# A modulation matrix summed on VectorE and ScalarE instead of TensorE, and an attention table built later

**Profile.** One profiled execution on the slowest core, in us unless ns is written; L12 is line 12 of the kernel. 1 busy time (PEld: TensorE's weight loads), 2 busy tenths in 40 slices (PEclk: granted clock), 3 DMA queues, 4 the chain that ended last, 5 costly groups with the idle time before them and its releaser, 6 DMA issues.

```text
span 2015.7 us, 28031 instructions
## 1 busy us (share of the span) xinstructions
PE 1915.7 (95%) x10572; PEld 1178.9 (58%) x10573; DVE 886.9 (44%) x1400; ACT 722.0 (36%) x1190; POOL 587.7 (29%) x624
## 2 busy tenths in 40 slices
PE   5997999989999999999999989999999999999998
PEld 3975333323333333333333279888888898898887
DVE  2646211212111212111222166658797575577983
ACT  3552111111111111111111156655665456646662
POOL 2321544433424443254534304000332030001340
PEclk8998999999999999999999989999999999999999
DMA  9999899998998999999999955445456464563553
GB/s 356 321 378 404 345 422 422 422 422 355 421 422 330 422 422 422 358 419 422 422 422 422 415 175 197 145 155 190 157 188 209 153 201 136 166 209 127 190 198 112
DMA packets 186557, 608.39 MB, mean 302 GB/s; under 512 B 10504, under 2 KB 115236, under 8 KB 133512
## 3 DMA queue, kind: packets, MB, share of 16 engines
q1 hardware_dynamic: 180976, 585.14, 75.6%
q0 software_dynamic: 5280, 22.00, 3.1%
q10 hardware_dynamic: 224, 0.19, 0.0%
HBM read 606.22 MB, written 9.26 MB: 305 GB/s over the span
## 4 chain that ended last, share of the span: by engine, by line
PE 71%; DMA 18%; DVE 5%; ACT 2%; SPq 2%; issue 1%; POOL 0%; DVEq 0%
PE bank L931 21%; PE bank L1318 15%; PE bank L969 11%; PE bank L1343 8%; DMA ring<-in_w_down 7%; PE bank L971 5%; DMA ring<-in_w_gate_up 4%; DMA side<-in_w_gate_up 3%; PE bank L1270 2%; DMA consts<-in_w_gate_up 2%; PE bank L1283 1%; DMA probs<-in_w_in 1%; PE bank L1040 1%; SPq L765 1%; DMA qkv<-in_w_gate_up 1%
## 5 line engine op out<-in xcount | busy, mean ns | idle before, releaser
L1318 PE MATMUL bank<-ring,qkv 128*64 128x512 f32 x2240 | 494.3, 595 | 24.9 <-DMA ring<-in_w_gate_up 19.4
L1318 PEld LDWEIGHTS bank<-ring,qkv 128*64 128x64 f32 x2240 | 155.3, 137 | 345.7 <-issue 294.1
L1802 DVE TENSOR_TENSOR split<-ring,split 128x2048 fp32r<-128x2048 f32 x104 | 249.4, 2398 | 115.4 <-ACT split L2243 115.2
L969 PE MATMUL bank<-hT_both,split 128*128 128x512 f32 x800 | 281.3, 396 | 0.4 <-DVE split L1802 0.4
L1343 PE MATMUL bank<-ring,qkv 128*64 128x512 f32 x1120 | 252.9, 597 | 7.0 <-DMA ring<-in_w_down 6.5
L2243 ACT ACTIVATE split<-ring 128x2048 fp32r<-128x2048 f32 x104 | 199.2, 1916 | 131.3 <-PE bank L931 126.2
L971 PE MATMUL bank<-hT_both,split 128*128 128x256 f32 x800 | 224.2, 280 | 0.0
L1790 DVE SCALAR_TENSOR_TENSOR out_halves<-bank,small,out_halves 64x512 fp32r<-64x512 f32 x70 | 52.5, 750 | 347.8 <-ACT out_halves L2226 347.3
L2215 ACT ACTIVATE qkv<-qkv 128x512 f32<-128x512 f32 x35 | 22.1, 631 | 499.7 <-DVE qkv L1776 499.7
L1776 DVE TENSOR_SCALAR qkv<-bank 128x512 f32<-128x512 f32 x35 | 24.2, 692 | 401.7 <-PE bank L1318 401.7
L2559 POOL TENSOR_TENSOR gated_hi<-probs 128x512 fp32r<-128x512 f32 x22 | 31.0, 1411 | 491.9 <-ACT probs L2388 491.9
(11 more groups left out here) (382 smaller groups left out, 3070.9 us busy)
## 6 DMA issues: line engine op xcount, KB each, us to landing
ring<-in_w_down SPq DMA_DIRECT2D x150, 1024.0 KB, 18.0
ring<-in_w_gate_up SPq DMA_DIRECT2D x70, 1024.0 KB, 19.2
probs<-in_w_gate_up SPq DMA_DIRECT2D x62, 1024.0 KB, 19.4
ring<-in_w_in SPq DMA_DIRECT2D x56, 1024.0 KB, 5.4
ring<-in_w_up SPq DMA_DIRECT2D x44, 1024.0 KB, 5.1
qkv<-in_w_gate_up SPq DMA_DIRECT2D x31, 1024.0 KB, 22.8
consts<-in_w_gate_up SPq DMA_DIRECT2D x31, 1024.0 KB, 21.8
side<-in_w_gate_up SPq DMA_DIRECT2D x31, 1024.0 KB, 24.7
```

The costliest lines, as they stand in the source:

```text
L969: pe.matmul(b[:, :].rearrange("p (h t) -> p h t", h=2), w_high[:, k, rows], hT_both[:, :, k, :], start=(k == 0), stop=False, skip_group_ch ...
L1318: last = pe.matmul(hidden[q][CAP * j:CAP * j + CAP, :], xgT[:, k % 4, k // 4, :], unit_at(k)[:, c:c + 512], start=False, stop=(k == KC - 1 ...
L1802: dve.tensor_tensor(low, unit_at(u % RING_L), high.bitcast(F32), ALU.subtract).then_inc(low_done, 1)
```

**Old kernel.**

- median of 3 runs: 2021.14 us (2019.9 to 2021.53)
- span of the profiled execution: 2015.7 us
- TensorE, VectorE, ScalarE, GpSimd busy: 95%, 44%, 36%, 29%
- DMA over the span: 608.39 MB, mean 302 GB/s
- first expert's products begin, last expert's end: 207.2 us, 1160.5 us

**Task.**

```python
def first_block(x, c, ...):
    cond = jax.nn.silu(c)                                  # 1 x 1024
    mod = cond @ w_ada[l] + b_ada[l]                       # 1024 x 6144: 24 MB of weights, one row of output
    sh_m, sc_m, gt_m, sh_f, sc_f, gt_f = jnp.split(mod, 6, axis=-1)
    h = rms_norm(x, g_pre_mix[l]) * (1 + sc_m[:, None, :]) + sh_m[:, None, :]
    proj = h @ w_in[l]                                     # q, k, v of both attentions
    y_a, y_b = fox_attention(...), moba_attention(...)
    mix = jnp.concatenate([y_a, y_b], axis=-1)
    x = x + gt_m[:, None, :] * rms_norm(mix @ w_out[l], g_post_mix[l])
    h = rms_norm(x, g_pre_ffn[l]) * (1 + sc_f[:, None, :]) + sh_f[:, None, :]
    y = moe_ffn(h, w_router[l], ..., w_gate_up[l], ..., w_down[l], ...)   # 32 experts, the 4 best per token
    return x + gt_f[:, None, :] * rms_norm(y, g_post_ffn[l])

def neighbourhood_attention(q, k, v, rpb):                 # second block
    bias = rpb[:, dr[None, :, None], dc[:, None, :]]
    s = jnp.einsum('bhqd,brqjhd->bhqrj', q_row, k_nb) + bias[None]
```

**Modification.** The last two thirds of `w_ada` (16 units, `MIX_ADA` and `FFN_ADA`) are no longer multiplied by TensorE. For each third ScalarE scales the first unit by its column of `cond`, in place; VectorE adds the other seven to it, one `scalar_tensor_tensor` of 128 by 2048 each, in the buffer of the unit just read. TensorE then sums the 128 partitions of the result with a product by a matrix of ones, on top of a product that puts `b_ada` there. The units get other buffers and another order, with those of `w_out` ahead of the last of them; a buffer is free again when the next step has read it. The order of the first loads for the experts follows. On GpSimd's queue the table of neighbours is built behind the last expert's staged copies.

```diff
-    order = [*range(FIRST_OUT_1 + 2), *OUT_1[2:], *range(FIRST_OUT_1 + 2, LAST_OUT_1)]
+    (m0, m1, m2, m3, m4, m5, m6, m7), (f0, f1, f2, f3, f4, f5, f6, f7) = MIX_ADA, FFN_ADA
+    out0, out1, out2, out3 = OUT_1
+    order = [*range(16), m0, 16, 17, 18, 19, m1, f0, m2, m3, m4, m5, m6, out0, f1, m7, out1, f2, out2, f3, out3, f4, f5, f6,
+             f7]
     slots = {u: u for u in range(RING)}
     slots.update({6: at_tables, 7: at_tables_2, 8: at_probs, 9: at_values})
-    slots.update({u: (u - 10) % RING for u in range(10, 26)})
-    slots.update({26: at_bands, 27: at_qkv, 28: at_side, 29: at_htok, 30: 4, 31: 5, 32: 0, 33: 1, 38: 2, 39: 3,
-                  34: 4, 35: 5, 36: at_bands, 37: at_side})
+    slots.update({u: (u - 10) % RING for u in range(10, 20)})
+    slots.update({m0: at_htok, m1: at_qkv, m2: 4, m3: at_htok, m4: 5, m5: at_qkv, m6: 4, m7: 5})
+    slots.update({f0: at_side, f1: at_htok, f2: 4, f3: at_htok, f4: at_bands, f5: 4, f6: at_htok, f7: at_bands})
+    slots.update({out0: 0, out1: 1, out2: 2, out3: 3})
...
-FIRST_OUT_1 = 2 * KC + len(IN1) + KC // 2
-
-LAST_OUT_1 = FIRST_OUT_1 + 2 + KC // 2
-OUT_1 = [FIRST_OUT_1, FIRST_OUT_1 + 1, LAST_OUT_1, LAST_OUT_1 + 1]
+FIRST_OUT_1 = KC + len(IN1)
+OUT_1 = list(range(FIRST_OUT_1, FIRST_OUT_1 + OUT_UNITS))
+
+
+MIX_ADA, FFN_ADA = (list(range(FIRST_OUT_1 + OUT_UNITS + KC * i, FIRST_OUT_1 + OUT_UNITS + KC * (i + 1))) for i in range(2))
+ACT_ADA = (MIX_ADA[0], FFN_ADA[0])
+DVE_ADA = (*MIX_ADA[1:7], FFN_ADA[1], MIX_ADA[7], *FFN_ADA[2:])
...
+        def ada_summed(u):
+
+            return (ada_act, ACT_ADA.index(u) + 1) if u in ACT_ADA else (ada_dve, DVE_ADA.index(u) + 1)
+
+        def first_free(u):
+
+            if u not in ACT_ADA and u not in DVE_ADA:
+                return unit_done, u + 1
+            return ada_summed(u + 1)
...
-                    sp.wait_ge(unit_done, first_held[u] + 1)
-                elif u == 26:
+                    sp.wait_ge(*first_free(first_held[u]))
+                elif u == MIX_ADA[0]:
+                    sp.wait_ge(*full("h3"))
+                elif u == MIX_ADA[1]:
+                    sp.wait_ge(*full("ascore17"))
+                elif u == FFN_ADA[4]:
                     sp.wait_ge(unit_done, KC + len(IN1))
...
+            sp.wait_ge(unit_done, OUT_1[1] + 1)
+            for u in (0, 1):
+                load_unit(0, u)
+            load_staged(1, 5)
             sp.wait_ge(*full("bturn7"))
             for u in (0, 1):
                 load_staged(1, u)
             sp.wait_ge(*full("bout3"))
             load_staged(1, 4)
-            sp.wait_ge(unit_done, 33 + 1)
-            for u in (0, 1):
+            for u in (10, 11):
                 load_unit(0, u)
-            sp.wait_ge(unit_done, 35 + 1)
-            for u in (4, 5):
+            sp.wait_ge(*full("mod7"))
+            load_unit(0, 5)
+            sp.wait_ge(*ada_summed(FFN_ADA[6]))
+            load_unit(0, 4)
+            sp.wait_ge(unit_done, first.units)
+            for u in (2, 3, 8, 9):
                 load_unit(0, u)
-            sp.wait_ge(unit_done, 37 + 1)
-            for u in (3, 5):
-                load_staged(1, u)
-            sp.wait_ge(unit_done, first.units)
-            for u in (2, 3, 8, 9, 10, 11):
-                load_unit(0, u)
+            sp.wait_ge(*full("mod11"))
+            load_staged(1, 3)
...
-                read(f"ada{r}")
+                summed = (MIX_ADA, FFN_ADA)[r - 1][-1]
+                pe.wait_ge(*ada_summed(summed))
                 for j in row_order(r):
-                    tile(pe.matmul(take(f"mod{4 * r + j}")[:, :], ones[32 * j:32 * j + 1, :],
-                                   modrows[r][32 * j:32 * j + 1, :], start=True, stop=True))
+                    b, column = take(f"mod{4 * r + j}"), 64 + 4 * r + j
+                    pe.matmul(b[:, :], ident[64:76, column:column + 1].broadcast_to([12, P]), bada, start=True, stop=False)
+                    tile(pe.matmul(b[:, :], ones, first_unit(summed)[:, 512 * j:512 * j + 512], start=False, stop=True))
...
-            ada_units(1, range(KC))
-            values("b", lambda h, c: proj1["vb"][:, c, h * DH:h * DH + DH])
-            ada_units(2, range(KC // 2))
-            ada_rows(1)
...
+            values("b", lambda h, c: proj1["vb"][:, c, h * DH:h * DH + DH])
+            ada_rows(1)
...
             last.then_inc(tile_rows, 1)
-            ada_units(2, range(KC // 2, KC))
             used(out_product(2, last_halves[2], (2, 3)))
             ada_rows(2)
...
+            def ada_step(u):
+
+                k, home = (u - MIX_ADA[0]) % KC, first_unit(u)
+                dve.wait_ge(*first_landed(u))
+                dve.wait_ge(*ada_summed(u - 1))
+                dve.scalar_tensor_tensor(out=home, in0=home, scalar=condrep[:, k, 0:1], in1=first_unit(u - 1), op0=ALU.mult,
+                                         op1=ALU.add).then_inc(ada_dve, 1)
...
+            ada_step(MIX_ADA[1])
             normalise()
-            first_low(8, 9, 10, 11)
+            first_low(8)
+            ada_step(MIX_ADA[2])
+            first_low(9)
+            ada_step(MIX_ADA[3])
+            ada_step(MIX_ADA[4])
+            first_low(10)
+            ada_step(MIX_ADA[5])
+            first_low(11)
+            ada_step(MIX_ADA[6])
+            ada_step(FFN_ADA[1])
+            first_low(12)
+            ada_step(MIX_ADA[7])
+            ada_step(FFN_ADA[2])
+            first_low(13)
...
             keep_scores("b", lambda tt, h: tables[:, tt, h, :])
-            normalise()
+            ada_step(FFN_ADA[3])
+            normalise(lambda: ada_step(FFN_ADA[4]))
             dve.wait_ge(vectors_in, VECTORS_IN)
-            await_full("ada1")
-            leave(dve.tensor_copy(modrows[1], bank("ada1")[:, :]), "ada1")
-            first_low(len(IN1))
+            first_low(14, 15)
+            ada_step(FFN_ADA[5])
             out_low("b")
             ada_rows(1, 0, 2 * [gate(gate_m, gpost_m)] + 2 * [shift(shift_f)])
-            first_low(*range(len(IN1) + 1, len(IN1) + 4))
+            ada_step(FFN_ADA[6])
+            ada_step(FFN_ADA[7])
...
-            ada(2, 2 * [gain(gain_f, gpre_f)])
+            ada_rows(2, 0, 2 * [gain(gain_f, gpre_f)])
...
+            def ada_start(u):
+
+                act.wait_ge(*first_landed(u))
+                act.activation(first_unit(u), first_unit(u), ACT.Copy, scale=condrep[:, 0, 0:1]).then_inc(ada_act, 1)
 
...
+            ada_start(MIX_ADA[0])
             first_high(5 + HALVES)
             exps()
+            ada_start(FFN_ADA[0])
             for i in range(6, len(IN1)):
                 if i + HALVES < len(IN1):
                     first_high(i + HALVES)
                 projections([IN1[i]], proj1)
-
-            def turn_and_out_high(s, between=()):
+                if i == len(IN1) - 2:
+                    first_high(12, 13)
...
-            turn_and_out_high("b", (len(IN1),))
-            first_high(*range(len(IN1) + 1, len(IN1) + 4))
+            first_high(14, 15)
+            turn_and_out_high("b")
             act.activation(spare, eps, ACT.Sqrt)
+            act.wait_ge(*ada_summed(FFN_ADA[7]))
             layer_squares("mix", 0)
...
-            for layer_ in range(LAYERS):
-                pool.dma_start(rpb_copies[layer_], rpb[layer_].rearrange("h r c -> (h r c)").partition_broadcast(GRID_W))\
-                    .then_inc(rpb_out, 16)
-
-            pool.wait_ge(rpb_out, 16 * LAYERS)
-            pitch = HEADS * RPB_HEAD
-            for layer_ in range(LAYERS):
-                for r in range(GRID_H):
-                    for rk in range(GRID_H):
-                        start = layer_ * GRID_W * pitch + (rk - r + NA_ROWS - 1) * RPB_ROW + NA_COLS - 1
-                        source = bass.AP(rpb_copies.tensor, start, [[pitch - 1, GRID_W], [RPB_HEAD, HEADS], [1, GRID_W]])
-                        to = neighbours[layer_, GRID_W * (r % 2):GRID_W * (r % 2) + GRID_W, r // 2, :,
-                                        GRID_W * rk:GRID_W * rk + GRID_W]
-                        pool.dma_start(to, source).then_inc(neighbours_out, 16)
...
             pool.dma_start(const("bands"), shape_table[:, bands_from:bands_from + bands_n]).then_inc(bands_in, 16)
+            for layer_ in range(LAYERS):
+                pool.dma_start(rpb_copies[layer_], rpb[layer_].rearrange("h r c -> (h r c)").partition_broadcast(GRID_W))\
+                    .then_inc(rpb_out, 16)
+            pool.wait_ge(rpb_out, 16 * LAYERS)
+            pitch = HEADS * RPB_HEAD
+            for layer_ in range(LAYERS):
+                for r in range(GRID_H):
+                    for rk in range(GRID_H):
+                        start = layer_ * GRID_W * pitch + (NA_ROWS - 1 - r + rk) * RPB_ROW + NA_COLS - 1
+                        source = bass.AP(rpb_copies.tensor, start, [[pitch - 1, GRID_W], [RPB_HEAD, HEADS], [1, GRID_W]])
+                        to = neighbours[layer_, GRID_W * (r % 2):GRID_W * (r % 2) + GRID_W, r // 2, :,
```

(68 more changed lines are left out.)

**Effect.** New time over old: 1.0105, so slower.

The changed kernel takes 2040.38 us (median of 4 runs, 2038.89 to 2044.2) against 2020.52 us before (4 runs, 2019.61 to 2021.53): a ratio of 1.0105, 95% interval 1.0092 to 1.0117. It is 20 us slower, about 1%.

A forecast was written before the change was run, and what follows sets the result against it. The prediction took the DMA to bound the kernel up to the last expert: 14.5 to 21.5 us saved, less 3, less 5, gives 6.5 to 13.5, taken as 11. It forecast 2010 us, between 1998 and 2024.

The forecast's parts named there:

- The DMA bounds the first block too, so bytes ahead of the experts are what counts: Up to the last expert: DMA busy throughout, 421 GB/s at 360 us, queue nearly as full in the first block.
- TensorE stands 11.5 us for the first unit of `w_out`: First block: the chain of waits was read as TensorE standing 11.5 us for that load.
- The products that TensorE loses count for nothing, and what replaces them wasn't priced: First block: the lost products are short and lay beside waits, counted as nothing; only 14 VectorE passes were named as added.
- VectorE has room for 14 passes of 2.30 us: First block: the passes take 32 us in all, on an engine busy 5.6 us of 20 at 100 us.
- The DMA idles 5 us more: Last units of `w_ada`: the running sum holds buffers, each load waits for a VectorE step; 5 us lost.
- The late table gives 3 us back: End of the experts: the table's two broadcasts are issued while the last w_down still lands; 3 us lost.
- What the move was to save in front: Ahead of the experts: 6.1 MB of table leave the queue, 14.5 us; up to 7 us more from its small pieces.
- The strongest way to the other side, 2027 us: Sums and late loads idle the DMA 20 us, first expert no sooner, late table delays second block 6 us; slower 0.16.

**Why the prediction was wrong.**

The main cause: the change leaves TensorE as much work for these two thirds as it had, but moves it from a place where it filled a wait to one where all else waits for it. Before, TensorE's products of the 16 units, the turned rows and the rows of `b_ada` were busy for 14.36, 2.88 and 2.12 us, 19.4 in all (busy us by line, the first column behind the length):

```profile
120.00:180.00 60.00, 14.36 (x128) 3.86 (x128) 1.00 1.00 410
...
120.00:180.00 60.00, 2.88 (x16) 0.91 (x16) 1.00 1.00 410
...
120.00:180.00 60.00, 2.12 (x16) 0.30 (x16) 1.00 1.00 410
```

After, the 16 full products that put `b_ada` into a bank and sum the 128 partitions are busy for 8.96 and 9.84 us, 18.8 in all:

```profile
150.00:190.00 40.00, 8.96 (x16) 2.33 (x16) 0.96 0.80 320
...
150.00:190.00 40.00, 9.84 (x16) 2.47 (x16) 0.96 0.80 320
```

Of the 19.4 us only 8.4 lay on the chain of waits of the kernel before:

```profile
128.50 0.99 PE bank L1090 x8
129.49 2.76 PE bank L1094 x24
...
166.77 3.57 PE bank L1094 x32
...
173.29 1.11 PE bank L1102 x8
```

Of the 18.8 us, 17.7 lie on the chain of the changed kernel. With the eight products for `b_ada` left out, half of the new ones, the first expert began 9.1 us sooner, and the ratio to the kernel before fell from 1.0105 (1.0092 to 1.0117) to 1.0035 (1.0018 to 1.0052). That is the largest part of the 14 us by which the first expert is late. The second part is waits behind the sums in VectorE's and ScalarE's queues: with five steps of the sums moved further back in these queues, behind TensorE's operands, the first expert began 3.4 us sooner, and with both edits 12.45 us sooner. The other 6.6 us of the loss are the late table at the end of the experts. But its move is even on the whole: with the table put back into the first block the changed kernel took 2039.92 us, a ratio of 1.0108 as against 1.0105; its first expert began at 225.91 us, 18.75 us later than in the kernel before, and from GpSimd's last copies to the second block it took 28.4 us, against 28.7 before. By these times the sums alone make the 20 us.

Point by point:

- *The DMA bounds the first block too, so bytes ahead of the experts are what counts.* This step failed, and with it the sum. With only the table moved, in the kernel before, the DMA's rate at 100 us fell from 346 to 172 GB/s, and the first expert began 0.7 us sooner instead of 14.5 to 21.5. A DMA share near 1 was read as a bound, while the loads were held by buffers that TensorE frees: from 60 to 210 us of the kernel before, SyncE's queue stood 73.0 and 23.0 us for two lines of TensorE's products before it asked for the next units of the first block. With the sums in place the table's bytes did count, but for 4.8 us. Nor is the experts' stretch bound by its loads alone: with the passes cut to 16 columns, which left most of the sum out, so that the router chose 32 blocks of rows instead of 35, it took 909.2 us from the first expert's products to GpSimd's last copies instead of 936.2, for the same 608.38 MB in all.
- *TensorE stands 11.5 us for the first unit of `w_out`.* It didn't. The chain of waits has that link, but TensorE was busy for 10.26 of its 11.51 us, with products of `w_ada` and of the second attention. A link of the chain says what the next work waited for, not that the engine was idle. The stretches around it in the kernel before (TensorE's busy us behind the length):

  ```profile
  120.00:140.00 20.00, 18.75 (x179) 11.54 (x178) 11.00 (x43) 13.72 (x50) 0.68 (x1) 1.00 0.97 392
  140.00:160.00 20.00, 19.33 (x129) 12.18 (x127) 12.62 (x12) 11.60 (x14) 0.00 (x0) 1.00 1.02 418
  ```

- *The products that TensorE loses count for nothing, and what replaces them wasn't priced.* The first half holds for 11.0 of the 19.4 us; the other 8.4 lay on the chain of waits. The second is where the loss comes from: the diff shows 16 products of 512 columns, and 17.7 us of them lie on the chain of the changed kernel, 9.3 more than before, where the sum of the prediction had nothing.
- *VectorE has room for 14 passes of 2.30 us.* The passes took 2.35 us each, near the forecast. Cut to 16 columns they gave back 0.6 us up to the first expert, and by an estimate some 5 us at most if the lower clock in that run is left out. So their length was not the main matter. Their places in the queue counted more, where a pass that waits for its load holds up the split behind it: TensorE's two new waits, 5.0 and 5.6 us, end with such splits and halves.
- *The DMA idles 5 us more.* The direction was right. From 100 to 160 us the shares of 0.80, 0.60 and 0.56 leave some 21 us of idle DMA, a part of them where the table's bytes had been. But it wasn't the bound: without the products for `b_ada` the shares there were 0.79, 0.59 and 0.61, and the first expert began 9.1 us sooner all the same.
- *The late table gives 3 us back.* The mechanism was right, copies beside the last `w_down`; the size was 4.8 us with the table moved alone and 6.6 us in the change. What the move was to save in front, 14.5 to 21.5 us, was 0.7 us in the kernel before and 4.8 us with the sums.
- *The strongest way to the other side, 2027 us.* It was that way, slower, with the first expert no sooner, some 21 us of idle DMA and 6.6 us at the late table; that the first expert could begin 14 us later wasn't thought of.

A way in which the 17.7 us of products might be cheaper is in the trace as well. The four products of a unit before, each 32 columns wide and into its own quarter of a bank, ran together: the 32 records of four units took 3.57 us, 0.11 us each, while a record of the new full-width products takes 0.53 us. The Trainium skill's page "TensorE: Matmul & The Clock Gate", section "Part 3: Packing small matmuls — row/col tiling", says that products in different column tiles run concurrently and gives a measured speedup of 2.38 times for three. From the formula that the Trainium skill gives there, one product's time and some 4 ns for each further tile, an estimate for four together is little more than one; this trace agrees, with 0.89 us for a unit's four products against 1.05 us for one of full width. A sum over partitions by such narrow products wasn't run here.

What stays open: how the rest of the 14 us, beyond what the two edits gave back, splits between waits and lower clock. From the end of the first scores to the first expert the granted clock was 0.86 in the mean, against 0.92 before, and no run held it fixed.

**What to carry to other kernels.**

A busy DMA queue was no bound here, as its loads were held by buffers: before calling one a bound, take some bytes out in thought, and ask what would issue the next load sooner. When work leaves an engine, price what must stay there to collect the result, and see whether the old work filled a wait that the new one doesn't. A pass that waits for a load holds up what stands behind it in its queue, so put it behind the operands that the bounding engine needs next; here that gave back 3.4 us, as part of the wait came back further on.

**What the runs showed of the hardware.**

The new products' time didn't go by their depth: one over 12 partitions (`b_ada`) took 1.05 us for its two records, one over 128 partitions (the sum) 1.06 us, both 512 columns wide and one behind the other. Four of one partition each, read from four different quarters of the partitions (the turned rows of the kernel before), took 1.11 us together. Behind the wait of 5.0 us TensorE ran slow for 3.6 us, with 0.64 us for three records of the projections instead of 0.36 us, near half its speed; the granted clock of the 10 us from 100 us was 0.83, so its lower level, 1.2 of 2.4 GHz, held for an estimated 3.4 us of them. That wait cost more than its length.
